# Expert weights in 2 MB items with 16 KB contiguous per partition, and w_down worked off in full rows

## The edit

Two neighbouring slots become one of 16 KB per partition, and the ring has six of them. An item is 2 MB: four rows per partition of w_gate or w_up, or two full rows per partition of w_down. There are 12 items per expert. A down item now touches all four column blocks, so each block is complete only in the fourth item; the first three blocks are reported by a new semaphore `down_ok`, and all four combines follow the last item. The assignment of feature indices to partitions changes with it (`ffn_dims`, the new `hid_dims`, the constant layouts and the router's weights). One release of a slot follows one 2 MB item.

```diff
-    return slice(256 * (k // 2) + k % 2, 256 * (k // 2) + 256, 2)
+    return slice(512 * (k // 4) + k % 4, 512 * (k // 4) + 512, 4)
+def hid_dims(f):
+    return slice(256 * (f // 2) + f % 2, 256 * (f // 2) + 256, 2)
...
-    moe_slots = [4, 5, 6, 7] + sorted(range(4), key=lambda i: free_at[i]) + [8, 9, 10, 11]
+    moe_slots = [4, 6] + sorted((0, 2), key=lambda i: max(free_at[i], free_at[i + 1])) + [8, 10]
     RING = len(moe_slots)
+    ITEMS = 2 * RING
...
-    wg_v = w_gate[0].rearrange("e (j p k) f -> e j p k f", p=P, k=2)
-    wd_v = w_down[0].rearrange("e (r k p) (j n) -> e j r p k n", p=P, k=2, n=1024)
+    wg_v = w_gate[0].rearrange("e (j p k) f -> e j p k f", p=P, k=4)
+    wd_v = w_down[0].rearrange("e (r p k) n -> e r p k n", p=P, k=2)
...
         with sp.Fori(0, E - 1) as e:
-            for i in range(RING, RING + 24):
-                if i == 15:
-                    sp.wait_ge(moe_used, e * 24 + (i - RING + 2))
-                elif i != 16:
-                    sp.wait_ge(moe_used, e * 24 + (i - RING + 1))
-                expert_item(e + 1 if i >= 24 else e, i % 24)
+            for i in range(RING, RING + ITEMS):
+                if i == 7:
+                    sp.wait_ge(moe_used, e * ITEMS + (i - RING + 2))
+                elif i != 8:
+                    sp.wait_ge(moe_used, e * ITEMS + (i - RING + 1))
+                expert_item(e + 1 if i >= ITEMS else e, i % ITEMS)
...
+                        for kp in range(2):
+                            if ei == 0 and m == 0:
+                                pe.wait_ge(xg_dve if kp else xg_act, g * 4 + (j + 1))
+                            if kp == 0:
+                                pe.wait_ge(ring_full[s], g * (16 * 8) + (fills[s] + 16 * (2 * ei + i // RING + 1)))
+                            for half in range(2):
+                                for kk in (2 * kp, 2 * kp + 1):
...
+                            if kp:
+                                last.then_inc(moe_used, 1)
+                            if ei == 0 and m == 0 and j < 3:
+                                gather(g, 2 * j + 2 + kp)
...
-                for j in range(8):
-                    half, r = j // 4, j % 4
-                    s = moe_slots[(16 + j) % RING]
+                for j in range(4):
+                    s = moe_slots[(8 + j) % RING]
...
-                    for n in range(2):
+                    for nb in range(4):
                         for kk in range(2):
-                            quad = 2 * ((r + n) % 2) + kk
-                            last = mm(bank[2 * half + n][32 * quad:32 * quad + 32, :], hT[:, 2 * r + kk, :],
-                                      w[:, kk, 512 * n:512 * n + 512], start=r < 2, stop=r >= 2)
-                    last.then_inc(moe_used, 1)
-                    if j in (5, 6):
-                        combine(g, ei, j - 5)
-                combine(g, ei, 2)
-                combine(g, ei, 3)
+                            quad = 2 * ((j + nb) % 2) + kk
+                            last = mm(bank[nb][32 * quad:32 * quad + 32, :], hT[:, 2 * j + kk, :],
+                                      w[:, kk, 512 * nb:512 * nb + 512], start=j < 2, stop=j >= 2)
+                        if nb == 3:
+                            last.then_inc(moe_used, 1)
+                        elif j == 3:
+                            last.then_inc(down_ok, 1)
+                for cb in range(4):
+                    combine(g, ei, cb)
...
                 for half in range(2):
-                    dve.wait_ge(moe_used, g * 96 + (24 * ei + 4 * half + 20))
                     for cb in (2 * half, 2 * half + 1):
+                        if cb == 3:
+                            dve.wait_ge(moe_used, g * 48 + (12 * ei + 12))
+                        else:
+                            dve.wait_ge(down_ok, g * 12 + (3 * ei + cb + 1))
                         v.tensor_tensor(yy[:, cb, :], bank[cb][:, :], m5[:, 512 * cb:512 * cb + 512], ALU.mult).then_inc(y_ok, 1)
```

More of the change, by code:

```diff
@@ L291, in build @@
     og_ok, og_pe, tg_ok = sem("og_ok"), sem("og_pe"), sem("tg_ok")
+    down_ok = sem("down_ok")
     moe_used, gathered, xg_act, xg_dve = sem("moe_used"), sem("gathered"), sem("xg_act"), sem("xg_dve")
@@ L375, in slot_buf, with pair_buf @@
         return ring[:, s, :] if s < 8 else (ring_b if s < 10 else ring_c)[:, s % 2, :]
-    wg_v = w_gate[0].rearrange("e (j p k) f -> e j p k f", p=P, k=2)
-    wu_v = w_up[0].rearrange("e (j p k) f -> e j p k f", p=P, k=2)
-    wd_v = w_down[0].rearrange("e (r k p) (j n) -> e j r p k n", p=P, k=2, n=1024)
+    def pair_buf(s):
+        return (ring[:, s:s + 2, :] if s < 8 else (ring_b if s < 10 else ring_c)[:, :, :]).rearrange("p a n -> p (a n)")
+    wg_v = w_gate[0].rearrange("e (j p k) f -> e j p k f", p=P, k=4)
+    wu_v = w_up[0].rearrange("e (j p k) f -> e j p k f", p=P, k=4)
+    wd_v = w_down[0].rearrange("e (r p k) n -> e r p k n", p=P, k=2)
     win_v = w_in[0].rearrange("(k p) n -> p k n", p=P)
@@ L422, in expert_item @@
             s = moe_slots[i % RING]
-            what, j = i // 8, i % 8
-            dst = slot_buf(s).rearrange("p (k c) -> p k c", k=2)
+            what, j = i // 4, i % 4
+            dst = pair_buf(s).rearrange("p (k c) -> p k c", k=2 if what == 2 else 4)
             if what == 2:
-                src = wd_v[bass.ds(e, 1), j // 4, j % 4]
+                src = wd_v[bass.ds(e, 1), j]
             else:
@@ L437, in _ @@
             if s < 4:
-                _, b0, q0 = items[max(n for n in range(n_items) if slot[n] == s)]
+                _, b0, q0 = items[max(n for n in range(n_items) if slot[n] in (s, s + 1))]
                 sp.wait_ge(lo_split, CHUNKS * b0 + 4 * q0 + 4)
@@ L445, in _ @@
         with sp.Fori(0, E - 1) as e:
-            for i in range(RING, RING + 24):
-                if i == 15:
-                    sp.wait_ge(moe_used, e * 24 + (i - RING + 2))
-                elif i != 16:
-                    sp.wait_ge(moe_used, e * 24 + (i - RING + 1))
-                expert_item(e + 1 if i >= 24 else e, i % 24)
-        for i in range(RING, 24):
-            sp.wait_ge(moe_used, 24 * (E - 1) + i - RING + 1)
+            for i in range(RING, RING + ITEMS):
[4 more added lines that the diff above has]
+                expert_item(e + 1 if i >= ITEMS else e, i % ITEMS)
+        for i in range(RING, ITEMS):
+            sp.wait_ge(moe_used, ITEMS * (E - 1) + i - RING + 1)
             expert_item(E - 1, i)
@@ L795, in _ @@
                 for m in range(2):
-                    for j in range(8):
+                    for j in range(4):
+                        i = 4 * m + j
+                        s = moe_slots[i % RING]
+                        w = pair_buf(s).rearrange("p (k c) -> p k c", k=4)
                         if ei == 0 and m == 0 and j == 0:
@@ L799, in _ @@
                             gather(g, 1)
[L800 to L812, removed]
-                        last.then_inc(moe_used, 1)
-                        if ei == 0 and m == 0 and j < 6:
-                            gather(g, j + 2)
+                        for kp in range(2):
[5 more added lines that the diff above has]
+                                for kk in (2 * kp, 2 * kp + 1):
+                                    quad = (kk + 2 * half) % 4
+                                    last = mm(bank[2 * m + half][32 * quad:32 * quad + 32, :],
+                                              xg[:, 4 * j + kk, CAP * ei:CAP * ei + CAP],
+                                              w[:, kk, 512 * half:512 * half + 512], start=j == 0, stop=j == 3)
+                            if kp:
+                                last.then_inc(moe_used, 1)
+                            if ei == 0 and m == 0 and j < 3:
+                                gather(g, 2 * j + 2 + kp)
                 pe.wait_ge(g_ok, g * 4 + (ei + 1))
@@ L829, in _ @@
                 pe.wait_ge(hid_ok, g * 4 + (ei + 1))
+                up_rows = gup[:, :, :].rearrange("p (m a) n -> p m (a n)", m=2)
                 for i in range(16):
-                    last = mm(bank[4][:, CAP * i:CAP * i + CAP], gup[:, i // 4, P * (i % 4):P * (i % 4) + P], stack,
+                    last = mm(bank[4][:, CAP * i:CAP * i + CAP], up_rows[:, i // 8, hid_dims(i % 8)], stack,
                               start=True, stop=True)
@@ L835, in _ @@
                 pe.wait_ge(g_ok, g * 4 + (ei + 2))
-                for j in range(8):
-                    half, r = j // 4, j % 4
-                    s = moe_slots[(16 + j) % RING]
+                for j in range(4):
+                    s = moe_slots[(8 + j) % RING]
                     pe.wait_ge(ring_full[s], g * (16 * 8) + (fills[s] + 16 * (2 * ei + 2)))
-                    w = slot_buf(s).rearrange("p (k c) -> p k c", k=2)
-                    for n in range(2):
+                    w = pair_buf(s).rearrange("p (k c) -> p k c", k=2)
+                    for nb in range(4):
                         for kk in range(2):
```

(20 more changed lines are left out.)

## The computation

```python
affinity = jax.nn.softmax(logits, axis=1)
gates, idx = lax.top_k(affinity, cap)                  # cap = 32, 16 experts
xe = jax.vmap(lambda hb, ib: hb[ib])(h, idx)
hid = jax.nn.silu(jnp.einsum('becd,edf->becf', xe, w_gate)) * jnp.einsum('becd,edf->becf', xe, w_up)
ye = jnp.einsum('becf,efd->becd', hid, w_down) * gates[..., None]
# ye is added into the rows idx of the output; w_gate, w_up: (16, 2048, 1024), w_down: (16, 1024, 2048)
```

## The kernel as it stood

| what | value |
|---|---|
| time, median of 3 | 1775.74 us |
| the profiled execution's own time | 1774.28 us |
| its span | 1772.3 us |
| TensorE busy | 1489.0 us, 84% |
| TensorE weight loads busy | 830.4 us, 47% |
| VectorE busy | 698.9 us, 39% |
| ScalarE busy | 354.9 us, 20% |
| main weight queue (q1) | 144576 packets, 580.95 MB, 84.2% of 16 engines |
| read from HBM | 589.80 MB, 334 GB/s over the span |
| median from issue to landing, w_gate / w_up / w_down into `ring` | 20.6 / 23.9 / 24.0 us |

### One profiled run, no edit

The page is one execution under the profiler, slowest core; times in us unless marked ns, Lnnn a source line. Parts: engine busy times, 40 slices in busy tenths (PEclk is TensorE's granted clock), DMA queues, the critical chain, the costliest instruction groups (busy, mean ns, idle before and its releaser), DMA issues.

```text
span 1772.3 us, 20240 instructions
## 1 busy us (share of the span) xinstructions
PE 1489.0 (84%) x7818; PEld 830.4 (47%) x7818; DVE 698.9 (39%) x1100; ACT 354.9 (20%) x622; POOL 99.8 (6%) x83
## 2 busy tenths in 40 slices
PE   2999999999999999989687678867887787887776
PEld 0558778877888877764122133211432122332112
DVE  1437777677767776652122022101211220222013
ACT  2433234233333345551000000000010000000001
POOL 0000000002331431000000000000000000000001
PEclk8999999999999999998888797778778886988787
DMA  9999657756747564588999999999999999999995
GB/s 342 386 356 292 219 199 251 277 181 208 246 157 268 203 242 167 188 317 317 420 418 415 416 420 416 416 417 420 415 415 418 419 415 416 418 418 415 416 420 228
DMA packets 155267, 593.24 MB, mean 335 GB/s; under 512 B 17838, under 2 KB 18214, under 8 KB 121390
## 3 DMA queue, kind: packets, MB, share of 16 engines
q1 hardware_dynamic: 144576, 580.95, 84.2%
q10 hardware_dynamic: 10606, 11.05, 2.1%
HBM read 589.80 MB, written 2.16 MB: 334 GB/s over the span
## 4 chain that ended last, share of the span: by engine, by line
PE 53%; DMA 32%; SPq 4%; DVE 4%; ACTq 2%; issue 2%; ACT 2%; POOL 0%; DVEq 0%; POOLq 0%
DMA ring<-in_w_up 12%; DMA ring_c<-in_w_up 9%; PE bank L529 8%; PE bank L531 7%; PE bank L530 7%; DMA ring_b<-in_w_down 5%; PE bank L845 5%; DMA ring<-in_w_gate 5%; SPq L429 4%; PE bank L780 4%; PE bank L810 4%; PE bank L831 3%; PE bank L525 2%; PE bank L527 2%; PE bank L526 2%; PE bank L771 2%
## 5 line engine op out<-in xcount | busy, mean ns | idle before, releaser
L810 PE MATMUL bank<-ring,xg 128*32 128x512 f32 x1536 | 241.6, 726 | 117.0 <-DMA ring<-in_w_up 54.1
L1236 DVE TENSOR_TENSOR whl<-ring,whl 128x512 fp32r<-128x512 f32 x280 | 214.0, 768 | 148.6 <-ACT whl L912 147.9
L912 ACT ACTIVATE whl<-ring 128x512 fp32r<-128x512 f32 x280 | 176.3, 630 | 301.9 <-PE bank L531 236.6
L529 PE MATMUL bank<-whl,uh 128*128 128x512 f32 x512 | 209.0, 408 | 4.8 <-DVE vv L1263 1.7
L531 PE MATMUL bank<-whl,ul 128*128 128x512 f32 x512 | 199.9, 390 | 0.0
L530 PE MATMUL bank<-whl,uh 128*128 128x512 f32 x512 | 199.6, 390 | 0.0
L1527 DVE COPY gup<-bank 128x512 f32<-128x512 f32 x32 | 22.1, 691 | 441.9 <-PE bank L810 441.9
L810 PEld LDWEIGHTS bank<-ring,xg 128*32 128x32 f32 x1536 | 36.2, 116 | 290.2 <-DMA ring<-in_w_up 136.9
L1219 DVE SCALAR_TENSOR_TENSOR part<-ring,csT,part 128x1024 f32<-128x1024 f32 x120 | 159.9, 1333 | 0.1
L1126 ACT ACTIVATE gup<-bank 128x512 f32<-128x512 f32 x32 | 18.7, 597 | 637.4 <-PE bank L810 637.4
L780 PE MATMUL bank<-yy,gcur 128*128 128x512 f32 x256 | 122.6, 611 | 14.2 <-DVE yy L1538 14.2
(11 more groups left out here) (224 smaller groups left out, 1479.9 us busy)
## 6 DMA issues: line engine op xcount, KB each, us to landing
ring<-in_w_gate SPq DMA_DIRECT2D x128, 1024.0 KB, 20.6
ring<-in_w_mod SPq DMA_DIRECT2D x96, 1024.0 KB, 7.2
ring<-in_w_up SPq DMA_DIRECT2D x64, 1024.0 KB, 23.9
ring<-in_w_down SPq DMA_DIRECT2D x64, 1024.0 KB, 24.0
ring<-in_w_in SPq DMA_DIRECT2D x54, 1024.0 KB, 5.3
ring_b<-in_w_up SPq DMA_DIRECT2D x32, 1024.0 KB, 26.7
ring_c<-in_w_up SPq DMA_DIRECT2D x32, 1024.0 KB, 26.0
ring_b<-in_w_down SPq DMA_DIRECT2D x32, 1024.0 KB, 18.9
```

Source lines behind the costliest of these rows:

```text
L529: mm(ps, hi[:, k, cols], wh, start=k == 0, stop=False)
L810: last = mm(bank[2 * m + half][32 * quad:32 * quad + 32, :], xg[:, 2 * j + kk, CAP * ei:CAP * ei + CAP], w[:, kk, 512 * half:512 * half + ...
L912: a(whl[:, cidx % (AHEAD + 1), 0, :], slot_buf(slot[n])[:, 512 * (k % 4):512 * (k % 4) + 512], ACT.Copy).then_inc(hi_split, 1)
L1236: v.tensor_tensor(whl[:, cidx % (AHEAD + 1), 1, :], slot_buf(slot[n])[:, 512 * (k % 4):512 * (k % 4) + 512], whl[:, cidx % (AHEAD + 1), 0, ...
```

## On the chip

New time over old: 1.0087, so slower.

The changed kernel takes 1790.29 us (median of 9 runs, 1786.05 to 1795.59) against 1774.52 us before (10 runs): 1.0087 times as long, 95% interval 1.0074 to 1.0101, or 16 us slower. 1766 us were predicted.

The account below looks back on a forecast made before the run. The prediction took the DMA transfers to set the pace in the expert stage. From 1776 us, 17 less for longer runs, plus 2 at the start and 5 at the end, gave 1766 us, range 1757 to 1780.

Parts of the forecast that it names:

- two edges: Stage start: later first refill with 2 MB items, +2 us; end: more combine behind last w_down item, about +5 us.
- The strongest way to a slower kernel: Expert stage: late combine delays next expert's w_gate items, transfers idle 2 us per expert, 30 us over 15, about 1796 us.
- The gain by longer runs: Expert-stage weight transfers: 16 KB runs reach 425 instead of 417 GB/s, 17 us less; 10 us if only matching 8 KB.

## Afterwards

### Why the prediction was wrong

**The main cause.** The change makes the feature index step by four float32 columns, and two sets of matmuls, the modulation sums ahead of the expert stage and the gathers of the experts' tokens in it, use that index on their weight operand. There a 128 x 128 load took 196 ns with the step of two and 329 ns with the step of four. That costs about 31 us: with neighbouring columns at both places (the features then in another order), and all else of the change kept, the kernel took 1759.33 us instead of 1790.29. The prediction gave this index no term at all. The failed step is its list of what stands against the gain, "two edges" of 2 and 5 us, which left out the loads.

The Trainium skill, SBUF — State Buffer, "Specifications (TRN2)", has SBUF lines of 16 bytes and asks for at least two hits in each for full bandwidth. The loads of the sums and the gathers agree with that rule: two of every second float32 share such a line (196 ns), every fourth has one to itself (329 ns). The transposes of `h` do not: they load weights by the same index, and took 209 ns with the step of two and 211 with the step of four. So the runs show the cost of the step at two places and not for every weight load; why the transposes are spared stays open.

**Where the loads bite, first place: the modulation sums, far ahead of the stage.** There the prediction expected nothing. Four groups of 16 loads, each load followed by a matmul of only 2 columns, took some 2 us each before and 3.7 to 3.9 us after. The granted clock had stayed at 2.4 GHz behind each; now it fell to 1.2 GHz for some 3 to 7 us behind each, and matmuls that took 0.39 us took 0.63. The stage began at 816.48 us instead of 801.53; the longer sums themselves are some 7 of these 15 us, and the rest is put down to the stretches at 1.2 GHz, 20 us in all. With the sums alone reading neighbouring columns the kernel took 1775.05 us, 15 us less, and the clock fell behind one sum only; with the step of four added to the sums and gathers of the kernel before, the stage started 15 us late in the same way and the kernel took 1790.85 us against 1774.05.

**Second place: the gathers at the start of each group of four experts.** A gather went from 1.21 to 2.13 us, and eight of them stand among the first 8 MB of a group. A 2 MB item was then used up every 6.1 us (two gathers with their matmuls, 3.06 us each), while a transfer of one takes 4.9 (2.10 MB at 428 GB/s). At each of the three later groups the transfers ran nearly dry for some 4 to 6 us (87 GB/s from 1074 to 1081 us), 15.7 us in all by the rates of the 44.7 us slices around them. With the gathers alone reading neighbouring columns the kernel took 1774.32 us, 16 us less. That the two numbers agree is chance: 5.7 us of the gaps stayed, so some 10 us came from the later groups, and some 5 from the first one, where the full ring waits for its first free slots (298 instead of 237 GB/s in the 34 us from the first gather on).

**The strongest way to a slower kernel** was said to be the late combine: it holds back the next expert's w_gate items, slots come free too late, and the transfers idle 2 us at each of 15 experts, 1796 us in all. The time came close, in part by luck, since 15 us of the loss lie ahead of the stage; the mechanism was half right. Within a group of four experts nothing idled (428 GB/s). With the slow loads gone, the six slots and the late combine left gaps of 1.6 us in all (fast loads at both places), 5.7 us (fast gathers alone) and some 4 us (step of two, 8 KB runs), in one trace of each. But late slots were part of it: the same slow gathers in the kernel with 1 MB items opened no gap at the later groups (415 to 420 GB/s). So gaps of 15.7 us need both, the slow gathers and the coarse ring. Which part of the coarse ring it is stays open: the size of the items, the late combine, or the wait that issues the last w_up item only when two more items are used up, now worth a 2 MB item each. The traces point to that wait: the two w_up items at a group's start were issued 12.5 us apart, with the gap in between, and 8.6 us apart with fast gathers, where the gap was smaller or missing. This wait alone wasn't tried.

**The gain by longer runs** was right in its rate and too small in its size. From the rates of 2, 4 and 8 KB, 426 GB/s were worked out for 16 KB, and 428 were measured. The prediction put the gain at 17 us; at 428 instead of 417 GB/s the same 382 MB take 24 us less.

**The edges.** At the start 2 us were expected from the coarser first release; from the first gather to the first refill it took 8.66 us instead of 5.43, and 7.04 with fast loads, so some 1.6 us of it were the item's size. At the end 5 us were expected; the combine behind the last w_down item went from 3.70 to 8.86 us, but the w_down matmuls were no longer broken up, and from the first of them to the end the kernel took 32.5 us instead of 29.9. That is 2.6 us, and TensorE's wait for the last w_down transfer, 2.51 us, is in it.

So the sum of the prediction, 1766 us, was that of a kernel without the slow loads; with neighbouring columns at both places 1759.33 us were measured, and the gain of 24 us instead of 17 is the main part of the difference.

### What to carry to other kernels

When a layout changes, list every operand that uses its index, matmul weights above all, and read the cost of one load at the new step from a run, place by place; here a step of four float32 columns cost 329 ns where two cost 196 at two places, and nothing at a third. 2 MB items with runs of 8 KB for w_gate and w_up and a step of two keep the weight loads fast and gave 1772.42 us, 2.5 us under the kernel before beside it; runs of 16 KB are worth some 13 us more only if the step does not come with them. And a stretch whose code is unchanged can still slow down: look for the first moment at which two traces part, not only at the stage that the change is about.

### What the runs showed of the hardware

- A weight load of 128 x 128 float32 for the sums and the gathers took 192 ns from neighbouring columns, 196 from every second and 329 from every fourth (medians). For the transposes of `h` it took 209 from every second and 211 from every fourth.
- Sixteen such loads with matmuls of 2 columns between them were followed by 3 to 7 us at a granted clock of 1.2 GHz in 12 of 12 cases when they took 3.7 to 3.9 us, and in 3 of 16 when they took 1.8 to 2.0; otherwise it stayed at 2.4 GHz. Through the first of these groups TensorE was busy without a break before and after the change.
- Transfers from HBM moved 387 GB/s in runs of 2 KB, 410 with 4 KB, 421 with 8 KB (1 MB items) and 428 with 16 KB (2 MB items).
